# Low parts in the routing stage: all on VectorE, GpSimd only for the index products

### Which function is being tuned?

```python
def block(hblk):
    q = (hblk @ wq).reshape(PEER_BLOCK, P_HEADS, 2, D_KEY_HALF)
    s = jnp.einsum('nhpd,hpkd->nhpk', q, keys).astype(jnp.float32)
    top_s, top_i = lax.top_k(s, P_TOPK)
    cand_s = (top_s[:, :, 0, :, None] + top_s[:, :, 1, None, :]).reshape(PEER_BLOCK, P_HEADS, P_TOPK * P_TOPK)
    cand_i = (top_i[:, :, 0, :, None] * N_KEYS + top_i[:, :, 1, None, :]).reshape(PEER_BLOCK, P_HEADS, P_TOPK * P_TOPK)
    best_s, best_pos = lax.top_k(cand_s, P_TOPK)
    idx = jnp.take_along_axis(cand_i, best_pos, axis=-1)
    gate = jax.nn.softmax(best_s, axis=-1)
    u = u_tab[idx]
    ...
    act = jax.nn.gelu(jnp.einsum('nd,nhkd->nhk', hblk, u))
```

### Which lines change?

The low parts that GpSimd made in the routing stage are made by VectorE. Those of the queries' weights and of the even matrices ahead stand behind the second top-16 of the head, ahead of the odd one's; the one left over (number 16) is made after the last head's sums.

```diff
@@ dve_route
                 dve.wait_ge(*d.now())
-                second_top.append(d.now())
                 o = h * 16
                 dve_top16(list(zip([BS[:, tb * 128 + o:tb * 128 + o + 16] for tb in range(2)],
                                    cut(BPh.bitcast(U32), 16, 2), cut(c1, 256, 2), cut(c2, 256, 2))), d)
+                if 1 <= h and h + 1 < HEADS:
+                    dve_lo(sp_, wq, h + 1, h + 1)
+                lead_lo(dve, 2 * h)
                 lead_lo(dve, 2 * h + 1)
...
-            for j in range(2 * HEADS + 1, LEAD_ROUTE, 2):
+            for j in range(2 * HEADS, LEAD_ROUTE):
                 lead_lo(dve, j)
@@ pool_route
             for h in range(HEADS):
-                if 1 <= h and h + 1 < HEADS:
-                    pool_lo(sp_, wq, h + 1, h + 1)
-                pool.wait_ge(*second_top[h])
-                lead_lo(pool, 2 * h)
-                if h == HEADS - 1:
-                    for j in range(2 * HEADS, LEAD_ROUTE, 2):
-                        lead_lo(pool, j)
                 TIf = tS[h % 2][2]
```

More of the change, by code:

```diff
@@ L1268, in peer @@
                    for q in range(NG)}
-        second_top = []
         def pe_route():
```

### Where does the old version spend its time?

How to read it: one execution, slowest core, us unless ns; L and a number is a source line. 1 busy time by engine, 2 the same in 40 slices (tenths; PEclk the granted TensorE clock), 3 DMA queues, 4 the chain that set the end, 5 groups by cost and what they waited for, 6 DMA issues and landing times.

```text
span 2811.4 us, 47803 instructions
## 1 busy us (share of the span) xinstructions
PE 2466.1 (88%) x19158; PEld 2213.9 (79%) x19158; DVE 1914.4 (68%) x3399; ACT 1303.7 (46%) x2194; POOL 520.6 (19%) x314
## 2 busy tenths in 40 slices
PE   7898787799999999878687799999999869767696
PEld 4895687699999999757687799999999659556695
DVE  3968698866666666554898766666666564556975
ACT  2326435754455454433437654554544344345313
POOL 2430062021112121000360111121211000012310
PEclk9999899899999999989899899999999989778898
DMA  7641342366666666534333365666656435122200
GB/s 290 252 184 56 120 144 98 105 215 221 212 223 216 219 217 214 177 135 146 109 136 106 124 221 212 224 213 222 216 214 215 161 132 176 54 105 90 90 1 16
DMA packets 64363, 455.53 MB, mean 162 GB/s; under 512 B 7136, under 2 KB 7264, under 8 KB 10640
## 3 DMA queue, kind: packets, MB, share of 16 engines
q1 hardware_dynamic: 60480, 438.40, 43.8%
q0 software_dynamic: 3664, 14.09, 1.4%
HBM read 451.41 MB, written 1.05 MB: 161 GB/s over the span
## 4 chain that ended last, share of the span: by engine, by line
PE 65%; DVE 18%; ACT 10%; issue 5%; POOL 1%; PEldq 0%; DMA 0%; DVEq 0%; PEld 0%; ACTq 0%; POOLq 0%
PE PS L294 64%; ACT rows L1457 2%; ACT HI L1527 2%; DVE route L1354 1%; DVE Y L2256 1%; DVE route L1351 1%; DVE route L1361 1%; DVE LO L524 1%; DVE route L1347 1%; DVE Cl L1554 1%; DVE Y L2258 1%; DVE route L1357 1%; DVE ring L329 1%; DVE route L1394 1%; ACT HI L1211 1%
## 5 line engine op out<-in xcount | busy, mean ns | idle before, releaser
L294 PE MATMUL PS<-h_part,HI 128*128 128x256 f32 x4800 | 899.8, 288 | 57.5 <-DVE LO L524 33.0
L294 PEld LDWEIGHTS PS<-h_part,HI 128*128 128x128 f32 x4800 | 779.2, 196 | 78.7 <-issue 36.6
L294 PE MATMUL PS<-h_part,LO 128*128 128x256 f32 x2400 | 687.5, 286 | 0.0
L294 PEld LDWEIGHTS PS<-h_part,LO 128*128 128x128 f32 x2400 | 469.9, 196 | 0.0
L1483 POOL TENSOR_TENSOR TMP<-TMP,gT 128x512 f16<-128x512 f16 x192 | 227.8, 1186 | 1094.2 <-DVE TMP L1475 1094.2
L294 PE MATMUL PS<-HI,Ch 128*128 128x512 f32 x1024 | 340.9, 414 | 23.9 <-DVE Cl L1554 23.9
L1527 ACT CAST HI<-ring 128x1024 fp32r<-128x1024 f32 x256 | 267.9, 1047 | 196.3 <-PE PS L294 196.3
L1663 DVE TENSOR_TENSOR LO<-ring,HI 128x1024 fp32r<-128x1024 f32 x200 | 244.8, 1224 | 111.5 <-ACT HI L1527 106.7
L1651 DVE TENSOR_TENSOR LO<-ring,HI 128x1024 fp32r<-128x1024 f32 x200 | 245.1, 1226 | 109.6 <-ACT HI L1211 109.6
L294 PE MATMUL PS<-LO,Ch 128*128 128x512 f32 x1024 | 317.9, 392 | 0.0
L294 PE MATMUL PS<-HI,Cl 128*128 128x512 f32 x1024 | 316.6, 390 | 0.0
(11 more groups left out here) (370 smaller groups left out, 3810.6 us busy)
## 6 DMA issues: line engine op xcount, KB each, us to landing
ring<-w_uv SPq DMA_DIRECT2D x200, 1024.0 KB, 4.9
ring<-w_ada SPq DMA_DIRECT2D x40, 1024.0 KB, 5.2
ring<-w_up SPq DMA_DIRECT2D x28, 1024.0 KB, 4.9
ring<-w_down SPq DMA_DIRECT2D x28, 1024.0 KB, 4.8
ring<-w_ad SPq DMA_DIRECT2D x24, 1024.0 KB, 5.1
ring<-w_abin SPq DMA_DIRECT2D x16, 1024.0 KB, 4.9
ring<-w_wq SPq DMA_DIRECT2D x16, 1024.0 KB, 5.0
ring<-w_min SPq DMA_DIRECT2D x16, 1024.0 KB, 5.0
```

Of the source, the lines that this page charges most:

```text
L294: return pe.matmul(out, lhsT, rhs, start=start, stop=stop)
```

### How long did it take before?

| what | before |
|---|---|
| time, median of 3 runs | 2812.69 us (2811.73 to 2813.64) |
| time of the profiled execution | 2812.73 us |
| its span | 2811.4 us |
| TensorE matmul busy | 2466.1 us (88%) |
| VectorE busy | 1914.4 us (68%) |
| ScalarE busy | 1303.7 us (46%) |
| GpSimd busy | 520.6 us (19%) |
| GpSimd, low parts of 128x2048 (L530), whole kernel | x37, 172.8 us, mean 4673 ns |

### What was expected?

VectorE was taken to bound the routing stage at 14.48 us a head; the change makes heads loops of 20 to 22 us. Two stages, each 31 to 44 us plus about 2, add 66 to 92 us: 2898 us, between 2868 and 2912.

### Did it help?

Change in run time: +3.3%.

With the change the kernel takes 2906.0 us (2905.78 to 2906.4, 4 runs) against 2813.07 us (2811.73 to 2813.64, 4 runs): ratio 1.0331, 95% interval 1.0313 to 1.0349, so 93 us or 3.3% slower.

What follows compares the result with a forecast made beforehand.

Steps and rivals of the forecast that it cites:

- The load on VectorE: Routing stage, each head: low parts of 2.21 and 1.12 us added, 0.96 us given back; a head grows about 2.4 us.
- The length of the loop: Routing stage: 11.6 us from head start to low part's end, then projection to next head; heads 20 to 22 us, not 14.48.
- the slow projection: TensorE, routing stage: 48 matmuls took 8.38 us after a pause; pausing some 6 us per head, the slow case was expected.
- The sum: Both routing stages: 31 to 44 us each over the heads, about 2 us more at the end; 66 to 92 us in all.
- What could have turned it: Routing stages: projections still hide behind VectorE, GpSimd's disturbance is larger, removed waits leave about 2795 us; faster by over 0.2%: 0.02.

### Why was the prediction right?

The prediction was 2898 us, 2868 to 2912; measured were 2906.0 us.

**The main cause.** The low part of the next head's query weights was moved behind VectorE's second top-16, and TensorE needs it for the projection whose scores VectorE needs next. So a head became one loop through both engines, 21.2 to 22.7 us in place of 14.48 us. Before, the scores were ready 0.25 to 0.27 us ahead of VectorE's next head in the steady heads, so there was next to no room for a later low part; the prediction did not say how little. With that one low part set at the start of the head instead, everything else as changed, the kernel took 2844.6 us: 61.4 us of the loss were the place. With only the low parts of the expert matrices given back to GpSimd it still took 2899.7 us.

**The load on VectorE.** About 2.4 us a head were forecast: two subtractions more, less 0.96 us that GpSimd's had cost. That was right: with the low part in the better place a head took 16.96 us against 14.48 us, 2.48 us more, and the kernel was 31.2 us slower than before. The 0.96 us came back as said: the sum of the two top-16 lists takes 0.69 us in all 16 heads of the kernel after; before, its median was 1.65 us. This also shows why the plain sum of VectorE's work would have forecast only a third of the loss.

The kernel before shows how the two engines disturb each other. A sum that starts at 383.07 us ends at 384.72 us, and GpSimd's subtraction of 379.52 to 384.17 us lies over it: the sum runs for its 0.69 us only about when the other is through. The Trainium skill ("SBUF — State Buffer", section "SBUF: two separate sides") says that VectorE and GpSimd share a port pair under "an exclusive lock, not a bandwidth split", which a VectorE instruction with two SBUF inputs also needs while GpSimd reads SBUF. The trace agrees for this pair of instructions; that a lock is the reason isn't tried apart here.

**The length of the loop.** From the head's start to the end of the low part 11.6 us were forecast; 390.91 to 402.52 are 11.61 us. From the projection's start to the next head 8.5 us were forecast without a pause of TensorE and 10.64 us with one; measured are 9.5 to 11.0 us, and 8.28 us where TensorE was kept busy. Heads of 20 to 22 us were forecast; 21.2 to 22.7 us were measured, at the long end and a little beyond.

**The clock.** The prediction took the slow projection from one row (8.38 us, after a pause) and said that a pause of some 6 us in each head would bring it back in each. It did not name the clock, which is what the runs show: in that row too the granted clock was 0.50 for its first 4 us (354 to 358 us), after 5 us with almost no matmul. In the kernel after, the pauses are 6.4 to 6.6 us in the first stage, and its projections take 7.3 to 8.7 us. With the pause filled with matmuls whose result nobody reads the granted clock was 1.00, a projection took 6.03 us and the kernel 2880.2 us, so 25.8 of the 93 us hang on the pause's effect on the clock; the twelve projections alone got 24.5 us shorter. The Trainium skill ("TensorE: Matmul & The Clock Gate", section "What's actually happening") has it that "the default state is throttled, and activity releases the throttle"; the rows agree, with 0.50 to 0.54 in the 4 us behind a pause and 1.00 where the pause was filled.

**The sum.** 31 to 44 us were forecast for the heads of a stage and 2 us for its end. In the first stage the last head starts 157.6 us after the stage's first low part, where it was 113.9 us, so 43.7 us later; from there to the first equality rows are 28.9 in place of 26.6 us, 2.3 us more. The stages grew by 46.0 and 47.6 us, at and a little over the 46 us that the sum allowed each. So the sum's upper end, 92 us, was the right one. The 2898 us left some weight to projections without the slow clock; all twelve were slow, 7.3 to 8.7 us, which makes the 8 us up to 2906 us.

**What could have turned it.** About 2795 us were named for the case that the projections still hide behind VectorE and GpSimd's disturbance is larger than one instruction shows; no sum stood behind that figure. With the low part at the start of the head the projections did hide, as VectorE waited for no scores in the steady heads, and the kernel was still 31.2 us slower than before: its heads of 16.96 us leave no room for a disturbance beyond the 0.96 us. TensorE's waits for GpSimd's query-weight parts, 9.6 us in the first stage, did vanish with the change, but 39.1 us of waits for VectorE's came in their place.

### What carries over to other kernels?

A slow engine with time to spare can be the right place for work that another engine's next step waits for: GpSimd took 4.65 us for what VectorE does in 2.2 us, but it started 1.3 us into the head, and the scores were ready just before VectorE came to need them. When work moves into another engine's stream, cost it by where it stands there: add up the chain from its new end through each consumer back to that engine, and compare that loop with the engine's own work. If the move is wanted, put first what another engine waits for; here that alone was worth 61.4 of the 93 us.

### What did the runs show that was not expected?

In the kernel after, with pauses that are nearly all 6.56 us, the projections alternate between two lengths: 8.59, 7.70, 8.71, 7.75, 8.73 and 7.79 us in the second stage. All start at the lower granted clock, and the higher level comes back earlier in every other one: in the stretch from 4 to 6 us after their start the first four have 0.53, 1.00, 0.50 and 1.00. Why it alternates isn't shown. And 528 matmuls whose results are thrown away made the changed kernel 25.8 us shorter.
